# Down projection as seven block products, with operand sums made on GpSimd in earlier stages

## What was changed

The prompt's down projection is cut into halves along tokens, along `d_ff` (even and odd chunks) and along output columns, and is computed as seven products of half-size blocks, each 11 chunks x 4 tiles x 3 matmuls of 512 columns. Four of the factors are sums of blocks of `w_down`, four are sums of blocks of the gated tokens. GpSimd makes the former during the prompt attention: SyncE loads pieces of `w_down` into two buffers and stores the results to a DRAM tensor `t_res`. GpSimd makes the latter in the up projection's odd chunks, and stores them to `s_res`. In stage h, the operands' halves sit in a ring of 11, the raw loads in six slots (four from step 22 on), and the decode tokens' matmuls come first in each of the first 22 steps. In the diff, cut to its core, removed lines are mostly left out:

```diff
+        def load_mix(sp, n):
+            j, e = divmod(n, 2)
+            for o in range(2):
+                k = P * (2 * j + o)
+                src = ins["w_down"][k:k + P, :].rearrange("p (c n) -> p c n", c=2)[:, :, 256 * e:256 * e + 256]
+                sp.dma_start(t_mix[e][:, 2 * o:2 * o + 2, :], src).then_inc(mix_loaded[e], 16)
+
+        def move_w(sp):
+            sp.wait_ge(prep_act, act_at[index[prep[-1]] + 1])
+            sp.wait_ge(prep_dve, dve_at[index[prep[-1]] + 1])
+            load_mix(sp, 0)
+            load_mix(sp, 1)
+            for n in range(FC):
+                j, e = divmod(n, 2)
+                sp.wait_ge(mix_step, n + 1)
+                sp.dma_start(t_res[j, :, :, 256 * e:256 * e + 256], t_mix[e][:, :, :]).then_inc(mix_stored[e], 16)
+                if 1 <= n < FC - 1:
+                    sp.wait_ge(mix_stored[1 - e], 16 * ((n - 1) // 2 + 1))
+                    load_mix(sp, n + 1)
+
+        def mix_w(pool, n):
+
+            j, e = divmod(n, 2)
+            b11, b12, b21, b22 = [t_mix[e][:, i, :] for i in range(4)]
+            pool.wait_ge(mix_loaded[e], 32 * (j + 1))
+            pool_settle(nc.gpsimd.tensor_tensor(b11, b12, b11, sub))
+            pool_settle(nc.gpsimd.tensor_tensor(b12, b22, b12, sub))
+            pool_settle(nc.gpsimd.tensor_tensor(b22, b22, b11, sub))
+            nc.gpsimd.tensor_tensor(b21, b21, b22, sub).then_inc(mix_step, 1)
+
         def sp_e(sp):
             sp.wait_ge(prep_done, index[("qn", 3, 2)] + 1)
             sp.dma_start(wide[:, :], ins["c_wide"]).then_inc(mla_loaded, 16)
+            move_w(sp)
             sp.wait_ge(score_done, N_ATT)
...
             load_latents(0)
             out_of_psum(pool, prep[-1])
             load_rotary(0)
+            for n in range(11):
+                mix_w(pool, n)
             pool.wait_ge(score_done, N_ATT // 2)
             load_rotary(1)
+            for n in range(11, 22):
+                mix_w(pool, n)
             for z in range(1, SETS):
                 slot_free(pool, z)
                 load_latents(z)
...
+            for e in range(2):
+                act.wait_ge(mix_stored[e], T_STORED)
 
...
                 store_gated(sp, c - 1)
+            sp.wait_ge(op_split, split_count(FC - 1, 5))
...
@@ -2498,6 +2543,33 @@
             late_tap(dve, FC - 1, 1)
             late_tap(dve, FC - 1, 0)
 
+        g_mix = at("g_mix", [P, 4, 512], 5440)
+        g_mix_loaded = sem("g_mix_loaded")
+        g_mix_stored = sem("g_mix_stored")
+        s_res = nc.dram_tensor("s_res", (FC // 2, P, 4, 512), F32, kind="Internal").ap()
+
+        def load_g(pool, j):
+            pool.wait_ge(g_stored, 32 * j + 32)
+            pool.dma_start(g_mix[:, :, :].rearrange("p (k h) t -> p k (h t)", h=2),
+                           g_res[bass.ds(2 * j, 2), :, NS:NS + SEQ].rearrange("k p t -> p k t")).then_inc(g_mix_loaded, 16)
+
+        def mix_g(pool, j):
+
+            pool.wait_ge(g_mix_loaded, 16 * j + 16)
+            a11, a21, a12, a22 = [g_mix[:, i, :] for i in range(4)]
+            nc.gpsimd.tensor_tensor(a22, a21, a22, add).then_inc(mix_step, 1)
+            pool.wait_ge(mix_step, FC + 4 * j + 1)
+            nc.gpsimd.tensor_tensor(a21, a11, a21, sub).then_inc(mix_step, 1)
+            pool.wait_ge(mix_step, FC + 4 * j + 2)
+            nc.gpsimd.tensor_tensor(a11, a22, a11, sub).then_inc(mix_step, 1)
+            pool.wait_ge(mix_step, FC + 4 * j + 3)
+            nc.gpsimd.tensor_tensor(a12, a12, a11, sub).then_inc(mix_step, 1)
+            pool.wait_ge(mix_step, FC + 4 * j + 4)
+            pool.dma_start(s_res[bass.ds(j, 1), :, :, :].rearrange("a p c t -> p (a c) t"), g_mix[:, :, :]).then_inc(g_mix_stored, 16)
+
+        def mix_stored_wait(pool, j):
+            pool.wait_ge(g_mix_stored, 16 * j + 16)
...
 
+            def refill(c):
                 pool.wait_ge(conv_dve, 2 * c)
                 nc.gpsimd.tensor_copy(e[:, :, 0:2], oldT[:, bass.ds(c, 1), :, :].rearrange("p a b j -> p (a b) j")
                                       ).then_inc(ext_old, 1)
+
+            def mixing(c, j):
+                refill(c)
+                load_g(pool, j)
+                pool.wait_ge(acc_out, acc_count(c, C22))
+                mix_g(pool, j)
                 keep(c)
+                mix_stored_wait(pool, j)
 
             keep(0)
...
+        RING, HALVES = 11, 2
+        NJ = FC // HALVES
+        ring_hi = [at(f"ring_hi{i}", [P, D], E0 + 8192 * i, F32R) for i in range(RING)]
+        ring_lo = [at(f"ring_lo{i}", [P, D], E0 + 8192 * i + 4096, F32R) for i in range(RING)]
+        d_raw = [at(f"d_raw{i}", [P, 3 * 512], E0 + o) for i, o in enumerate((113312, 119456, 90112, 96256, 148416, 154560))]
+        ln2g = at("ln2g", [P, D], E0 + 102400)
...
+        H_PARTS = ((("g", 0, G_LOW), ("w", 0)), (("g", 1, G_LOW), ("w", 1)), (("s", 0), ("t", 3)), (("s", 3), ("t", 0)),
+                   (("s", 1), ("t", 1)), (("s", 2), ("w", 1)), (("g", 1, G_HIGH), ("t", 2)))
+        SET_X, SET_Y = (6, 7, 0, 1), (2, 3, 4, 5)
+        H_BANKS = (SET_X, SET_X, SET_Y, SET_X, SET_Y, SET_X, SET_Y)
+        H_FIRST = (True, False, True, True, False, False, False)
+        DEC_BANK, TURN_BANK = 4, 5
+        N_PARTS = len(H_PARTS)
+        NK = N_PARTS * NJ
+
+        raw_slot, raw_turn, raw_prev, seen = [], [], [], {}
+        for m in range(NK):
+            i = m % 6 if m < 2 * NJ else m % 4
+            raw_slot.append(i)
+            raw_turn.append(sum(1 for q in raw_slot[:-1] if q == i))
+            raw_prev.append(seen.get(i))
+            seen[i] = m
+
+        def raw_free(eng, m):
+
+            if m < 2 * NJ:
+                eng.wait_ge(d_used, m + 1)
+            else:
+                eng.wait_ge(d_split, m + 1)
+
+        def used(eng, m):
+
+            p, j = divmod(m, NJ)
+            if p < 2:
+                eng.wait_ge(d_used, m + 2)
+            elif j < NJ - 1:
+                eng.wait_ge(d_used, 2 * NJ + (p - 2) * (NJ - 1) + j + 1)
+            else:
+                eng.wait_ge(part_done, 4 * p + 4)
...
         def load_d(sp, m):
+            p, j = divmod(m, NJ)
+            a, b = H_PARTS[p]
+            x, done = d_raw[raw_slot[m]], d_loaded[raw_slot[m]]
+            if a[0] == "g":
+                sp.wait_ge(g_stored, 16 * (2 * j + a[1] + 1))
+                src = g_res[2 * j + a[1], :, a[2]]
+            else:
+                sp.wait_ge(g_mix_stored, 16 * (j + 1))
+                src = s_res[j, :, a[1], :]
+            sp.dma_start(x[:, 0:512], src).then_inc(done, 16)
+            if b[0] == "w":
+                k = P * (2 * j + b[1])
+                if p < 2:
+                    sp.dma_start(x[:, 512:1536], ins["w_down"][k:k + P, :]).then_inc(done, 16)
+                else:
+                    sp.dma_start(x[:, 512:1024], ins["w_down"][k:k + P, 512:1024]).then_inc(done, 16)
+            else:
+                sp.wait_ge(mix_stored[0], T_STORED)
+                sp.wait_ge(mix_stored[1], T_STORED)
+                sp.dma_start(x[:, 512:1024], t_res[j, :, b[1], :]).then_inc(done, 16)
 
         def step_high(act, m):
+            act.wait_ge(d_loaded[raw_slot[m]], 32 * (raw_turn[m] + 1))
+            nc.scalar.activation(ring_hi[m % RING][:, :], d_raw[raw_slot[m]][:, 0:1024], ACT.Copy).then_inc(d_high, 1)
 
         def step_low(dve, m):
...
+            for m in range(2, NK):
+                if raw_prev[m] is not None:
+                    raw_free(sp, raw_prev[m])
+                load_d(sp, m)
+                if m == 3:
+                    sp.wait_ge(g_stored, 16 * (FC - 1))
+                    sp.dma_start(g_dec[0][:, :, :], g_res[0:FC:2, :, 0:NS].rearrange("k p t -> p k t")).then_inc(old_loaded, 16)
+                if m == 4:
                     store_gated(sp, FC - 1)
+                if m == 6:
                     sp.wait_ge(g_stored, 16 * FC)
+                    sp.dma_start(g_dec[1][:, :, :], g_res[1:FC:2, :, 0:NS].rearrange("k p t -> p k t")).then_inc(f_loaded[0], 16)
+                    for i in range(2):
+                        sp.wait_ge(h1_stored[i], 16 * (5 - i))
+                if m == 11:
+                    sp.wait_ge(g_mix_stored, 16 * NJ)
+                    sp.dma_start(ydr[:, :], h1_res[0:NS, :]).then_inc(y_loaded[0], 16)
+                if m == 28:
+                    raw_free(sp, 2 * NJ - 1)
+                if m in Y_LOAD_AT:
+                    load_y(sp, Y_LOAD_AT[m])
+                if m == 24:
+                    for t, name in ((ln2g, "ln2_g"), (ln2b, "ln2_b")):
+                        sp.dma_start(t[:, :], ins[name].rearrange("(a d) -> a d", a=1).broadcast_to((P, D))).then_inc(gain_loaded, 16)
+            for t in range(NT - 1):
+                sp.wait_ge(y_ready, t + 2)
+                sp.dma_start(outs["y_prompt"][0, P * t:P * t + P, :], y[t][:, :]).then_inc(old_loaded, 16)
 
...
         def act_h(act):
             for m in range(2, NK):
+                if m >= RING:
+                    used(act, m - RING)
```

(257 more changed lines are left out.)

181 lines of the change are left out of this document (10 added, 171 removed).

## The computation

```python
def conv_ffn(h, conv_prev, w_ffn_in, conv_w, conv_b, w_down):
    T = h.shape[1]
    a, up = jnp.split(h @ w_ffn_in, [D_FF], axis=-1)
    ext = jnp.concatenate([conv_prev.astype(a.dtype), a], axis=1)
    conv = conv_b + sum(conv_w[j] * ext[:, j:j + T] for j in range(CONV_W))
    return (jax.nn.silu(conv) * up) @ w_down, ext[:, T:]
...
    h = layer_norm(DN_ALPHA * h1 + ffn, ln2_g, ln2_b)
```

## Where the time went without the edit

| what | before |
|---|---|
| time, median of 3 runs | 1609.27 us (1607.76 to 1609.58) |
| profiled execution, its own time | 1610.04 us |
| its span | 1608.2 us |
| TensorE busy | 1525.5 us, 95% of the span |
| VectorE busy | 932.4 us, 58% |
| ScalarE busy | 667.5 us, 42% |
| GpSimd busy | 164.8 us, 10% |
| DMA | 171.50 MB, mean 107 GB/s |
| 128x512 fill on GpSimd (`v_t`) | 524 ns |
| matmuls of the down projection's prompt tokens | 3 x 352, mean 394 to 400 ns in the records |

### Profiler output for the unedited kernel

How to read it: one execution, slowest core, us unless ns; L and a number is a source line. 1 busy time by engine, 2 the same in 40 slices (tenths; PEclk the granted TensorE clock), 3 DMA queues, 4 the chain that set the end, 5 groups by cost and what they waited for, 6 DMA issues and landing times.

```text
span 1608.2 us, 28976 instructions
## 1 busy us (share of the span) xinstructions
PE 1525.5 (95%) x11157; PEld 1282.6 (80%) x11157; DVE 932.4 (58%) x1761; ACT 667.5 (42%) x1283; POOL 164.8 (10%) x265
## 2 busy tenths in 40 slices
PE   5999999889899999898999999999999999999994
PEld 5989997656566665555888999999999998877683
DVE  6615302655555555555668877777777764354485
ACT  2245322543365643333224545555545443332241
POOL 2100000210000024430111000000000000000030
PEclk9999998889899999999999999999999999999997
DMA  7221111201101057662223222222222237645492
GB/s 248 85 67 58 53 36 32 70 25 37 36 2 28 1 223 236 229 218 92 92 92 94 79 71 73 71 75 79 79 79 79 79 130 264 185 147 192 147 304 80
DMA packets 108805, 171.50 MB, mean 107 GB/s; under 512 B 9786, under 2 KB 75192, under 8 KB 108680
## 3 DMA queue, kind: packets, MB, share of 16 engines
q1 hardware_dynamic: 93882, 117.74, 23.2%
q0 software_dynamic: 14688, 52.43, 9.5%
q10 hardware_dynamic: 144, 0.07, 0.0%
HBM read 142.59 MB, written 27.62 MB: 106 GB/s over the span
## 4 chain that ended last, share of the span: by engine, by line
PE 66%; DVE 3%; ACT 2%; issue 2%; DMA 1%; POOL 0%; SPq 0%; ACTq 0%; DVEq 0%; POOLq 0%
PE ps L2236 9%; PE ps L2235 9%; PE ps L2234 9%; PE ps L210 8%; PE ps L211 7%; PE ps L212 7%; PE ps L1268 4%; PE ps L1619 3%; PE ps L1598 2%; PE ps L1305 2%; PE ps L1645 2%; PE ps L1282 2%; PE ps L2758 1%; DMA ring_c<-in_cache_ckv,row_at 1%; ACT sprob L1706 1%
## 5 line engine op out<-in xcount | busy, mean ns | idle before, releaser
L2234 PE MATMUL ps<-t_hi,op_hi 128*128 128x266 f32 (+1 forms) x672 | 191.6, 285 | 2.4 <-DVE gap_hi L2458 2.4
L2236 PE MATMUL ps<-t_hi,op_lo 128*128 128x266 f32 (+1 forms) x672 | 192.2, 286 | 0.0
L2235 PE MATMUL ps<-t_lo,op_hi 128*128 128x266 f32 (+1 forms) x672 | 192.0, 286 | 0.0
L210 PE MATMUL ps<-w_hi,hT_hi 128*128 128x256 f32 (+2 forms) x504 | 142.4, 282 | 3.3 <-DVE hT_lo L324 3.3
L2234 PE MATMUL ps<-h1T_hi,op_hi 128*128 128x266 f32 x504 | 143.4, 285 | 1.0 <-DVE gap_lo L2470 1.0
L2236 PE MATMUL ps<-h1T_hi,op_lo 128*128 128x266 f32 x504 | 144.1, 286 | 0.0
L2235 PE MATMUL ps<-h1T_lo,op_hi 128*128 128x266 f32 x504 | 143.4, 285 | 0.0
L210 PE MATMUL ps<-d_hi,g_hi 128*128 128x512 f32 x352 | 140.8, 400 | 1.2 <-issue 1.2
L211 PE MATMUL ps<-w_lo,hT_hi 128*128 128x256 f32 (+2 forms) x504 | 141.6, 281 | 0.0
L212 PE MATMUL ps<-w_hi,hT_lo 128*128 128x256 f32 (+2 forms) x504 | 141.5, 281 | 0.0
L211 PE MATMUL ps<-d_lo,g_hi 128*128 128x512 f32 x352 | 138.9, 395 | 0.0
(11 more groups left out here) (351 smaller groups left out, 3459.1 us busy)
## 6 DMA issues: line engine op xcount, KB each, us to landing
d_raw<-in_w_down SPq DMA_DIRECT2D x66, 512.0 KB, 3.6
f_raw<-in_w_ffn_in SPq DMA_DIRECT2D x88, 256.0 KB, 3.4
g_res<-gap_lo SPq DMA_DIRECT2D x22, 528.0 KB, 3.6
g_raw<-g_res SPq DMA_DIRECT2D x44, 192.0 KB, 3.9
w_raw<-in_w_in SPq DMA_DIRECT2D x6, 1024.0 KB, 5.3
xs<-in_x_prompt SPq DMA_DIRECT2D x8, 512.0 KB, 4.6
h_res<-xs POOLq DMA_DIRECT2D x8, 512.0 KB, 3.3
wo_raw<-in_w_o SPq DMA_DIRECT2D x2, 2048.0 KB, 8.7
```

The costliest lines, as they stand in the source:

```text
L210: nc.tensor.matmul(out, ah, bh, start=start, stop=False)
L2234: nc.tensor.matmul(o, ah, bh, start=FIRST_IN[q] and k == 0, stop=False, skip_group_check=again)
L2235: nc.tensor.matmul(o, ah, bl, start=False, stop=False, skip_group_check=again)
L2236: last = nc.tensor.matmul(o, al, bh, start=False, stop=k == 3, skip_group_check=again)
```

## A guess before measuring

The prediction took TensorE to set the end where the change acts, and summed 1609.3 - 31 + 7 + 5 - 2 = 1588 us, between 1574 and 1608, with chances of 0.83 for faster by over 0.2% and 0.13 for slower.

## On the chip

The edit cost 0.91% of the run time.

The change made the kernel 0.9% slower: 1623.57 us median (1616.80 to 1626.51, 10 executions) against 1608.51 us (1604.30 to 1609.58, 10 executions), a ratio of 1.0091 with a 95% interval of 1.0075 to 1.0107. The prediction was 1588 us, with 1608 us as its upper bound.

The account below looks back on a forecast made before the run.

Parts of the forecast that it names:

- fewer matmuls (924 for 1056): Prompt's down projection, stage h: 132 matmuls of 512 columns go, at 0.23 us each, 31 us off TensorE's path.
- decode attention late, by the rounds of sums: Prompt attention on GpSimd: 22 rounds at about 7 us, 154 us against 147.5 us of waiting; decode attention about 5 us late.
- gap of TensorE at the start of the down projection: Start of stage h: decode matmuls wait for gated columns, transferred behind two steps' loads; a new gap of about 7 us.
- tail after the last matmul: End of the kernel: only one tile is left there, which may give 2 us.
- the strongest way to the other side: Prompt attention: subtractions over 1 us, slowed loads, rounds of 8.7 us, decode attention 45 us late; about 1615 us; slower: 0.13.
- GpSimd's sums in the up projection cost nothing: Stage g: the sums there sit in slack of GpSimd, and VectorE and ScalarE have room; no added time.

## Afterwards

### Why the prediction was wrong

The main cause of the slowdown is that the sums of `w_down` pieces, put on GpSimd into the idle time of prompt attention, did not fit there: 22 rounds, of 8.2 us or more each but for the first, ended 25 us after the time at which the first cache gather for decode had been issued before (596.6 against 571.6 us), and ScalarE waited 24.3 us for the last store before it could begin decode attention. With only the loads of the pieces issued earlier, so that a round took 5.6 us, the kernel took 1595.8 us instead of 1623.6, and was faster than the kernel before by 0.8% (0.6 to 1.0%). So the prediction had the mechanism right and sized this term wrongly.

Point by point, in the profiled executions, as the prediction's terms and what they measured:

| term | predicted, us | measured, us |
|---|---|---|
| fewer matmuls (924 for 1056) | -31 | -31.8 |
| decode attention late, by the rounds of sums | +5 | +28.8 |
| gap of TensorE at the start of the down projection | +7 | +10.7 |
| stall at the change from six raw slots to four | not seen | +4.2 |
| tail after the last matmul | -2 | -0.2 |
| sum | -21 | +11.7 |

- **The matmuls** were sized rightly, by taking the distance from one start to the next (0.23 us) and not the length of a record (0.40 us); 132 of them at 0.23 us are 30.4 us. From its first to its last matmul of the down projection TensorE took 264.7 us before, and 232.9 us after without the 4.2 us stall.
- **The rounds of sums** are the step that failed. The prediction had the mechanism: a piece is loaded only after the sums before it, and the rounds fill two waits of 147.5 us in all. It put a round at 7 us, with some 5 us for the load and 0.5 us for each subtraction. The load's part measured 5.1 us. A subtraction of 128x256 took 0.72 us and the next began 0.80 us after its start, so four took 3.2 us and not 2. The price came from GpSimd's 128x512 fill (524 ns), which reads nothing, while a subtraction reads two operands: at the fill's size, 128x512, GpSimd's sums in the up projection took 1277 ns at best. The Trainium skill has a rate for them: GPSIMD Engine Reference, section 3.1 (Elementwise — side-by-side cycle accounting), gives about 2.6 cycles per element for two-input operations. At the 1.2 GHz that its section 1 (Specifications) gives for GpSimd, this is an estimate of 555 ns for 256 elements and 1109 ns for 512. The shortest ones in the trace, 722 and 1277 ns, agree with that rate in their difference, 555 ns for 256 elements; each is 0.17 us above the estimate, and no run shows what these are.
- **How a small error became a large one.** The predicted 154 us of rounds were already 6.5 us more than the 147.5 us of idle time (entered as 5), so what a round took beyond 7 us fell on the path. By 22 x 8.3 us the gathers would have come 35 us late; they came 25 us late, since the first two pieces were loaded ahead and the rounds took 175 us in all (70 us of subtractions, 104.5 us of waiting for loads). With two of the four subtractions left out the round was 6.6 us, the rounds ended in time, and the kernel took 1593.4 us. The prediction did name this outcome, with rounds of 8.7 us and 1615 us, as the strongest way to the other side; at 13% for a slower kernel it was held far too unlikely for a sum whose margin was a few us over 22 repetitions of an unmeasured price. Its round came out nearly right, but not by its terms (subtractions of over 1 us; 0.8 us measured). And its 1615 us does not follow from its 45 us: the prediction's own sum with 45 us in place of 5 gives 1628 us. That 1615 lies near the measured 1623.6 us is luck.
- **The idling cost more than the wait.** TensorE itself waited 21.8 us for ScalarE and 4.2 us for a gather, but stage g ended 28.8 us later. In the 20 us without a matmul the granted clock went to 0.56, and it was 0.76 in the next 20 us against 1.00 before the change, so the first transposes ran slowly: groups of 4, 12 and 16 took 1.12, 2.77 and 3.44 us, where such groups had taken 0.60, 1.47 and 1.97 us in the kernel before. That is 3.3 us.
- **The gap at the start of the down projection** was foreseen, with 7 us for 10.7 (10.6 us of idle time). The small transfer that the decode matmuls need went out behind 1.5 MB of other loads, 2.1 us after the last matmul of stage g started, and took 8.6 us from issue to landing, where the prediction had taken 5.5 us from the kernel before and allowed 1.5 us for the loads ahead. With it issued earlier the gap vanished, the kernel took 1616.9 us instead of 1623.6, and in the profiled execution 7 of the 10.6 us came off the stretch to the end; new waits of 2.3 and 1.8 us took 4.1 us back.
- **The stall of 4.2 us** was missed: after step 21 the number of raw slots goes from six to four, and for two steps no load runs ahead. No run tested this; it is read from the code and the timelines.
- **The tail** gave nothing. TensorE ends with one tile as foreseen, but VectorE does not: it norms all eight prompt tiles at the end, the last four 5.2 us apart, and began them late, at 1573 us; the chain that ended last shows the last operand splits ahead of them waiting for loads of 4.9 and 4.6 us. It stopped 12.8 us after the start of the last matmul (1598.05 to 1610.8 us), much as the 10.5 us of before.
- **That GpSimd's sums in the up projection cost nothing** held: the first and the last matmul of one of its lines start 434.0 us apart in both executions (884.1 to 1318.1 and 912.9 to 1346.9 us).

What stays open: without the rounds at all the kernel took 1589.6 us, 6.2 us less than with early loads and 3.8 us less than with two of the four subtractions. Whether these differences are the rounds' own work and traffic or the executions' own variation is not settled.

### What to carry to other kernels

Work that is put into another engine's idle time is free only up to the end of that time: multiply a round by its count, compare with the idle time in the trace, and when the margin is a few per cent, give the overrun the weight of an even chance. Take a round as a chain (load, compute, store) and look first at whether its load can be issued before the compute of the round ahead; here that one change of order was worth 28 us. Price an operation by a row of the same kind, with as many operands read, or run a bound from it.

### What was not expected of the hardware

- GpSimd's two-operand subtraction was steady in prompt attention beside a VectorE that was busy for 84 of 145 us: 722 to 752 ns for the first of each round. In the up projection, at 128x512, the same kind of operation took from 1277 to 2246 ns.
- A piece's load landed in a median of 3.8 us, but GpSimd waited 5.1 us for it. After the sums that ended at 424.45 us SyncE issued the store at 424.48 and the two loads from 425.07 us on, 1.67 us for both issues, and the next sums began at 429.51 us.
